# First two value tiles opened together: products with the high parts of both first, products with the low parts behind them

### What does this kernel compute?

```python
def rms_norm(x, g):
    xf = x.astype(F32)
    y = xf * lax.rsqrt(jnp.mean(xf * xf, axis=-1, keepdims=True) + RMS_EPS)
    return (y * g.astype(F32)).astype(x.dtype)
...
for i in range(DEPTH):
    hp = rms_norm(xp, norm_g[i])
    ...
    if i % N_MIXERS == 0:
        yp, sp = pool_mixer(hp, zero_prefix, 0, w_in_pool[j], pool_mix[j], pool_scale[j], w_out_pool[j])
    else:
        yp, kp, vp, lp = fox_prompt(hp, w_in_attn[j], b_forget[j], w_out_attn[j])
    xp = xp + yp
...
def fox_project(h, w_in, b_f):
    proj = h @ w_in
    q, k, v, z, f = jnp.split(proj, [ATTN_WIDTH, 2 * ATTN_WIDTH, 3 * ATTN_WIDTH, 4 * ATTN_WIDTH], axis=-1)
    logf = jax.nn.log_sigmoid(f.astype(F32) + b_f.astype(F32))
    return q.reshape(shp), k.reshape(shp), v.reshape(shp), z, logf
```

### Which lines change?

On TensorE, value tiles 0 and 1 of the first quarter are no longer computed one after the other. `first_values` opens both halves of PSUM, issues for tile 0 and then for tile 1 all products with the high parts of the activations (48 matmuls each), then `norm_sum`, then the 24 products of each tile with the low parts. `norm_spread` follows tile 1, where it stood inside it, and its last block goes beside tile 1. On VectorE the first low parts are made earlier between the additions to x, those of rows 4 to 7 behind the last addition, and `norm_row` comes after the first `value_out`. On GpSimd and ScalarE the weights of ("v", 0, 2) are split one row of x earlier. The number of matmuls and of other operations stays as it is.

```diff
--- before.py
+++ after.py
@@ -536,10 +536,9 @@
             for k in range(1, 4):
                 square_sum(1, k)
             low(N_MIX + 1)
-            for k in range(4, 6):
-                square_sum(1, k)
+            square_sum(1, 4)
             low(N_MIX + 2)
-            for k in range(6, KT):
+            for k in range(5, KT):
                 square_sum(1, k)
 
             k_rows = cache_k[0].rearrange("n k h d -> (n k) (h d)")
@@ -635,7 +634,7 @@
                     for k in range(4):
                         norm_tile(1, k)
             for k in range(4, KT):
-                if k == 6:
+                if k == 5:
                     high(N_MIX + 2)
                 norm_tile(1, k)
             root(1)
@@ -787,7 +786,7 @@
                                           start=True, stop=True)
                 mm.then_inc(pe_rb, 1)
 
-            def value_tile(q, j, ready=None, then=None):
+            def value_tile(q, j):
 
                 half, width = tile_start(("v", q, "t", j)), VALUE_WIDTH[q]
                 for k in range(KT):
@@ -795,8 +794,6 @@
                     s = SLOT[CH_AT[c]]
                     if at == 0:
                         wait_low(pe, CH_AT[c])
-                    if ready:
-                        ready(k)
                     c = slice(width * at, width * at + width)
                     for i in range(3):
                         first = T * k + P * (3 * j + i)
@@ -806,11 +803,39 @@
                         nc.tensor.matmul(out, high, w_hi[s][:, c], start=k == 0, stop=False)
                         nc.tensor.matmul(out, high, w_lo[s][:, c], start=False, stop=False)
                         mm = nc.tensor.matmul(out, low, w_hi[s][:, c], start=False, stop=k == KT - 1)
-                    if then and k == 1:
-                        then()
                     if (q, j) == (0, 2) and k + 1 in (VALUE_ROWS[0][0], VALUE_ROWS[0][0] + VALUE_ROWS[0][1]):
                         mm.then_inc(pe_v, 1)
                 mm.then_inc(tile_done[half], 1)
+
+            def first_values():
+
+                halves = [tile_start(("v", 0, "t", j)) for j in range(2)]
+                width = VALUE_WIDTH[0]
+                for low in range(2):
+                    for j, half in enumerate(halves):
+                        for k in range(KT):
+                            c, at = value_chunk(0, k)
+                            s = SLOT[CH_AT[c]]
+                            if low:
+                                pe.wait_ge(dve_h, KT + k + 1)
+                            elif j == 0:
+                                if at == 0:
+                                    wait_low(pe, CH_AT[c])
+                                pe.wait_ge(act_h, KT + k + 1)
+                            c = slice(width * at, width * at + width)
+                            for i in range(3):
+                                first = T * k + P * (3 * j + i)
+                                out = ps[:, 3 * half + i, 0:width]
+                                if low:
+                                    mm = nc.tensor.matmul(out, hl[:, KT * T + first:KT * T + first + P], w_hi[s][:, c],
+                                                          start=False, stop=k == KT - 1)
+                                else:
+                                    nc.tensor.matmul(out, hl[:, first:first + P], w_hi[s][:, c], start=k == 0, stop=False)
+                                    nc.tensor.matmul(out, hl[:, first:first + P], w_lo[s][:, c], start=False, stop=False)
+                        if low:
+                            mm.then_inc(tile_done[half], 1)
+                    if not low:
+                        norm_sum(1)
 
             def sample_decay_rows():
                 pe.wait_ge(dve_cs, 1)
@@ -894,9 +919,8 @@
                         row_tile(c + (j,), n, y_hi, y_lo, 2, lambda k: pe.wait_ge(dve_y, 4 * g + 2 * (i // 2) + k + 1),
                                  P * j, 512)
                 elif c == ("v", 0, 0):
-                    value_tile(g, 0, ready=lambda k: pe.wait_ge(dve_h, KT + k + 1))
-                    norm_sum(1)
-                    value_tile(g, 1, then=lambda: norm_spread(1, ("v", 0, "t", 0)))
+                    first_values()
+                    norm_spread(1, ("v", 0, "t", 1))
                     value_tile(g, 2)
                 elif kind == "v" and g and i == 0:
                     for j in range(3):
@@ -1279,8 +1303,10 @@
                 elif i < 2 or g == NG - 1:
                     for j in range(4):
                         add_out(c, j)
-                        if c == ("o", NG - 1, 3):
-                            norm_low(1, j)
+                        if c == ("o", NG - 1, 2) and j >= 2:
+                            norm_low(1, j - 2)
+                        if c == ("o", NG - 1, 3) and j < 2:
+                            norm_low(1, 2 + j)
             for k in range(4, KT):
                 norm_low(1, k)
 
@@ -1371,13 +1397,13 @@
 
             V.tensor_copy(own_x[:, :, :], x[:, :, SEQ - P:SEQ + NQ]).then_inc(dve_own, 1)
             norm_factor(1)
-            norm_row(1, ("v", 0, "t", 0))
             dve.wait_ge(ld_bf, 16)
             link(V.memset(lf[0][:, TT, :], 0.0))
             dve.wait_ge(dve_own, 1)
             r_own = r_bc[:, SEQ - P:SEQ + NQ]
 
             value_out(0, 0)
+            norm_row(1, ("v", 0, "t", 1))
             value_out(0, 1)
             low(CH_AT["q", 0, 2])
             value_out(0, 2)
```

### What does the profiler show before the change?

The page is one execution under the profiler, slowest core; times in us unless marked ns, Lnnn a source line. Parts: engine busy times, 40 slices in busy tenths (PEclk is TensorE's granted clock), DMA queues, the critical chain, the costliest instruction groups (busy, mean ns, idle before and its releaser), DMA issues.

```text
span 1093.9 us, 16188 instructions; the slowest of 8 cores (1061.7 to 1093.9 us)
## 1 busy us (share of the span) xinstructions
PE 1023.8 (94%) x7258; PEld 973.1 (89%) x7258; DVE 568.3 (52%) x766; ACT 204.0 (19%) x253; POOL 329.9 (30%) x185
## 2 busy tenths in 40 slices
PE   5799999999999999999999998986999999998886
PEld 4799999999999999999999998986999999954456
DVE  5795335582336583336683438367466522044465
ACT  6311101002111002111011117143000001033242
POOL 5521313112213203122112128345444411134333
PEclk9899999999999999999999999698999999989898
DMA  8112111111111112021011112065377611187540
GB/s 252 30 30 50 47 49 58 49 30 58 40 58 58 30 30 67 30 77 40 29 49 49 31 68 68 1 173 152 100 234 229 193 40 59 39 213 233 174 171 21
DMA packets 29151, 93.29 MB, mean 85 GB/s; under 512 B 3413, under 2 KB 5749, under 8 KB 29050
## 3 DMA queue, kind: packets, MB, share of 16 engines
q1 hardware_dynamic: 19322, 58.22, 17.7%
q0 software_dynamic: 9328, 33.84, 10.6%
q10 hardware_dynamic: 432, 0.19, 0.1%
HBM read 90.04 MB, written 2.20 MB: 84 GB/s over the span
## 4 chain that ended last, share of the span: by engine, by line
PE 83%; DVE 9%; issue 1%; ACT 1%; another core or an unknown queue 1%; DVEq 0%
PE ps L730 62%; PE ps L759 3%; PE ps L806 3%; PE ps L807 3%; PE ps L808 3%; DVE hl L1113 2%; PE ps L920 2%; PE ps L842 1%; PE ps L978 1%; PE ps L1016 1%; PE ps L964 1%; PE ps L928 1%; DVE x L1221 1%; DVE pp_nm L1493 1%
## 5 line engine op out<-in xcount | busy, mean ns | idle before, releaser
L517 POOL TENSOR_TENSOR w_lo<-w_raw,w_hi 128x1024 fp32r<-128x1024 f32 (+2 forms) x98 | 222.3, 2277 | 608.2 <-ACT w_hi L592 608.0
L730 PE MATMUL ps<-hl,w_hi 128*128 128x344 f32 (+1 forms) x1920 | 359.7, 323 | 22.0 <-DVE hl L1113 19.5
L730 PEld LDWEIGHTS ps<-hl,w_hi 128*128 128x128 f32 x1920 | 315.0, 190 | 24.8 <-issue 14.8
L730 PE MATMUL ps<-hl,w_lo 128*128 128x344 f32 (+1 forms) x960 | 205.2, 322 | 0.0
L592 ACT CAST w_hi<-w_raw 128x1024 fp32r<-128x1024 f32 (+2 forms) x105 | 101.3, 973 | 477.0 <-DMA w_raw<-in_weights 446.9
L730 PEld LDWEIGHTS ps<-hl,w_lo 128*128 128x128 f32 x960 | 162.5, 190 | 0.0
L1221 DVE TENSOR_TENSOR x<-x,ps 128x1032 f32<-128x1032 f32 x64 | 78.5, 1228 | 69.9 <-PE ps L730 69.5
L806 PE MATMUL ps<-w_hi,hl 128*128 128x256 f32 (+1 forms) x288 | 85.6, 297 | 5.2 <-DVE hl L1113 4.8
L730 PE MATMUL ps<-y_hi,w_hi 128*128 128x344 f32 (+1 forms) x384 | 81.3, 320 | 2.9 <-DVE t L1208 1.6
L807 PE MATMUL ps<-w_lo,hl 128*128 128x256 f32 (+1 forms) x288 | 84.0, 292 | 0.0
L808 PE MATMUL ps<-w_hi,hl 128*128 128x256 f32 (+1 forms) x288 | 83.8, 291 | 0.0
(11 more groups left out here) (208 smaller groups left out, 1287.1 us busy)
## 6 DMA issues: line engine op xcount, KB each, us to landing
w_raw<-in_weights SPq DMA_DIRECT2D x86, 512.0 KB, 5.6
x<-in_x_t SPq DMA_DIRECT2D x8, 516.0 KB, 15.1
w_raw<-in_weights SPq DMA_DIRECT2D x16, 256.0 KB
d_sb<-decay SPq DMA_DIRECT2D x2, 512.0 KB, 6.9
w_raw<-in_weights SPq DMA_DIRECT2D x2, 408.0 KB
out_k<-k_all SPq DMA_DIRECT2D x1, 528.0 KB
out_y<-out_g SPq DMA_DIRECT2D x2, 264.0 KB, 2.1
k_raw<-in_cache_k,k_idx POOLq DMA_INDIRECT x32, 7.0
```

The costliest lines, as they stand in the source:

```text
L517: nc.gpsimd.tensor_tensor(w_lo[s][:, 0:width], w_raw[s][:, 0:width], w_hi[s][:, 0:width].bitcast(F32), ALU.subtract).then_inc(pool_wl, 1)
L730: mm = nc.tensor.matmul(out, w, a[b], start=first and i == 0, stop=last and i == 2)
```

### How fast was the old version?

| | us |
|---|---|
| median of 3 runs | 1093.97 (1093.43 to 1102.17) |
| the profiled launch, its own time | 1095.73 |
| span of its slowest core (core 1), first to last instruction | 1093.9 |
| spans of all cores | 1061.7 to 1093.9 |
| TensorE matmuls on core 1, busy | 1023.8 (94%) |
| VectorE busy | 568.3 (52%) |
| GpSimd busy | 329.9 (30%) |
| ScalarE busy | 204.0 (19%) |

### What did the forecast say?

TensorE standing still or running slowly was taken as the bound; on core 1, 677.0 + 0.1 + 9.0 + 22.37 = 708.5 against 719.2, 10.7 us less, gave 1083.3 us, range 1078.5 to 1090.

### Did it help?

New time over old: 0.9931, so faster.

The kernel after runs at 1087.77 us (median), before at 1094.16 on the same chip; the ratio is 0.9931, 95% interval 0.9913 to 0.9949. On a second chip it was 0.9913 (0.9884 to 0.9943), 1087.46 against 1095.37. So the gain is 7.5 to 9.5 us, under 1% by both ratios (the second interval reaches a little beyond), and the time lies inside the forecast range, 4.5 us above the forecast of 1083.3. In some launches two or more cores had a lower granted clock and took 12 to over 100 us longer, and the ratios, other than the medians, leave these out where they could be told apart.

The account below looks back on a forecast made before the run.

Parts of the forecast that it names:

- What could be had: TensorE, first value to first query matmul on core 1: 31.4 us of work took 45.2, so at most 13.8 us.
- The start: First value matmul on TensorE: starts at 677.0, 3.0 us later than before, half of it waiting for row 7.
- The exclusion: VectorE low parts and GpSimd operations reading SBUF exclude each other; a low part ends 1.09 us behind the GpSimd operation.
- High products, `norm_sum`, the cover: TensorE runs 96 high products unbroken for 12.05 us; the last square sum ends 0.8 us before `norm_sum` needs it.
- The sum on core 1: First query matmul on core 1: due at 708.5 against 719.2, 10.7 us less.
- The other cores that lost 45 us here gain the same: Value stage on the other cores: those that lost 45 us gain as core 1 does, core 3 some 7 us.
- What carries it to the end: Stages behind the value stage: none waits for an absolute time, so core 1's span falls from 1093.9 to 1083.2 us.
- Falls and stays: Rival, value stage: the clock falls and stays down, 7 us slower than before, 1101 us; chance 0.04.
- Falls once: Rival, new TensorE gaps: the clock falls once and returns, costing 1.6 us, 1085 us; chance 0.14.
- The query stage falls better: Rival, query stage: shifted loads put a small VectorE instruction ahead of GpSimd's, up to 4 us more saved, 1079.5; chance 0.18.
- Thin cover: Rival: GpSimd and VectorE chain delays `norm_sum`, or weight loads meet the gain; 2 to 7 us lost, 1087; chance 0.20.
- The exclusion costs nothing: Rival: low part 0 precedes GpSimd's first sum, start up to 1.5 us earlier, at most 0.8 gained, 1082.5; chance 0.07.

Follow-up runs that it names:

- e4: The changed kernel with all eight low parts moved behind the last addition to x; ratio 0.9905 to the kernel before.
- e2: The changed kernel measured again without edit, on another chip; ratio 0.9913 to the kernel before.
- e6: The changed kernel with only TensorE's new order; low parts and the third value chunk's weights as in the kernel before; ratio 0.9994 to the kernel before.
- e10: The changed kernel with the second half of PSUM opened only when tile 1's high products begin; ratio 0.9924 to the kernel before.
- e1: The kernel before measured again without edit, on another chip; ratio 1.0001 to the kernel before.

### Why was the prediction nearly right, step by step?

- **What could be had.** The work of 31.4 us was right: 31.45 measured, on every core, with the clock at 1.00.
- **The start.** Forecast 3.0 us later, 3.19 measured. The first low part was forecast to last 3.44 us and did. The delays were right: the tiles of rows 6 and 7 were due at 669.25 and 672.8 and began at 669.20 and 672.72 (667.76 and 671.28, plus the 1.44 us by which this trace runs ahead). The rivals called them gaps of 0.8 and 0.7 us, and there are three, of 0.16, 0.29 and 0.42: a part of each delay stands in no idle time. The tile from 667.76 to 671.28 took 3.10 us besides its 0.42 gap, and a tile without one 2.83, so some quarter of a microsecond of the delay stands outside the bracket.
- **The exclusion.** Right in size: the low part from 659.75 ended at 663.19, about 1.1 us behind the first of GpSimd's two sums, as in the earlier trace rows. That one waits for a whole instruction of the other is what "SBUF — State Buffer", "Who interferes with whom", of the Trainium skill states, and the trace agrees. The prediction gave the second half of that section too broadly: the section frees a VectorE instruction with one input in SBUF only outside the two-port modes, and the earlier trace rows show a one-input instruction on `lf` held up to 2.36 us. e4 shows the cost whole: without these four between the additions the start comes 1.7 us earlier. The forecast missed that GpSimd's third sum would wait 1.08 us for its square, which changed nothing: it ended at 670.4 on the axis of before, forecast 670.5.
- **High products, `norm_sum`, the cover.** Unbroken 12.1 us, `norm_sum` 1.96 us; the last sum 1.20 us ahead where 0.8 was forecast. No wait for a low part.
- **The sum on core 1.** Forecast 10.7 us less, measured 10.57 from the mark.
- **The term that was mis-sized** is the base of it: "The other cores that lost 45 us here gain the same". I took core 1's 45.21 us as what the kernel before loses, and for core 3 a fixed lead. In fact each core draws 41, 42 or 45 us anew, 42.8 in the mean. The stage then gives 11.3 instead of 13.8 us, the gain 8.2 instead of 10.7, and the forecast would have been about 1086 us, 2 below the measured median, instead of 4.5. A launch takes as long as its slowest core, so the mean of the cores is an approximation for it; core 1's own mean gain of 9.3 us lies near it. The sign stood in the trace already: two of the eight cores showed 41.0 us. I had used core 3 to price the work behind `norm_sum`, and did not ask why its clock was back earlier.
- **What carries it to the end.** The launch's gain is the stage's, within the scatter. Core 1's span was 1084.4 us where 1083.2 was forecast: 12.0 us less at the first query matmul, 2.1 less from there to the first key matmul (146.35 to 144.22), and 4.6 more behind it (228.4 to 233.0). In e2's trace the last part took 226.1, so it varies by more than this, and no regular loss shows in the means of the cores (see e2). The fourth query chunk, due at 707, was split from 705.71 on, 707.15 on the axis of before.
- **The rivals.** *Falls and stays* did not happen. *Falls once* did not in the change, but did in e6, for 1.5 us. *The query stage falls better*: it takes 145.8 us after and 145.5 before, no difference. *Thin cover*: it held in the change, and gave way in e10 once the start moved forward by 1.5 us. There the loss was not the 0.2 us of waiting but 1.5 us of clock; I had written that a start 2 us earlier "would have waited for the sum", which is the smaller part. *The exclusion costs nothing*: it did not happen, the first low part took its 3.44 us; see e4.

### What carries over to other kernels?

Before a gain is summed up from one trace, read the stage on all cores: where a stage has several lengths (here 41 to 45 us), its mean over the cores is the better base, and what separated them here was a clock that fell behind a wait and came back early or late. When a reorder delays its own first instruction, ask which wait it really needs: opening the second half only where it is first written, and keeping low parts out of the way of additions that free a tile, gave back the whole 3.2 us. And shortening one chain is only worth it while the chain beside it keeps its cover, since in e10 a wait of 0.2 us came with 1.5 us lost to the half clock.

### What did the hardware show that I had not expected?

- Gaps of TensorE and the clock: behind a gap of 2.0 us the granted clock fell to 1.2 GHz on every core of e1, and behind one of 3.2 us for a moment on every core of e6 (stage 32.98 us). Behind 1.37 us it stayed at 2.4 GHz on all cores of the change and of e4; behind 0.23 us ahead of the one-column products of `norm_sum` it fell on six cores of eight. Length alone does not order these.
- Full occupation alone does not bring the clock back at once: core 7 of e1, busy without a break from 692 to 699.5 with `norm_sum` at the head of it, stayed at 0.50 for all of that time.
- The clock also fell while TensorE was busy throughout: on core 5 of e1, 2.7 us behind the start of the one-column products of `norm_sum`, it went to 0.50 for 3.4 us.
- The exclusion can cost a small VectorE instruction many times its own length: one of 128x144 elements took 0.30 us with GpSimd idle, and the next, where GpSimd started 0.03 us ahead of it, 2.50.
